# Two dots, others, two dots; one column half of sums, others, the other half

### Which function is being tuned?

```python
def peer(x, w_pq, sub_keys, u_tab, v_tab):
    ...
        best, j = lax.top_k(cand, PEER_TOPK)
        eidx = jnp.take_along_axis(cidx, j, axis=-1).reshape(PEER_BLOCK, PEER_HEADS * PEER_TOPK)
        gate = jax.nn.softmax(best, axis=-1).reshape(PEER_BLOCK, PEER_HEADS * PEER_TOPK)
        u = u_tab[eidx]
        a = jax.nn.gelu(jnp.einsum('td,tkd->tk', xb, u).astype(jnp.float32), approximate=False) * gate
        return jnp.einsum('tk,tkd->td', a.astype(xb.dtype), v_tab[eidx])
```

### What was edited?

Two `yield` statements are added. Ahead of a turn's third dot VectorE's stream gives the time n + 0.29 (the turn's dots stand at n + 0.2), and ahead of the second column half TensorE's stream gives n + SPAN + 0.89 (the turn's sums stand at n + SPAN + 0.7). Pieces of other streams with nominal times between these now stand between the two parts of a turn. No instruction is added, removed or altered, and the semaphores `dotted` and `v_used` are still raised by a turn's last dot and last product.

```diff
@@ -2524,6 +2524,8 @@
                             dve.wait_ge(u_loaded[n % RING_U], FULL * (n // RING_U + 1))
                             for e in range(G):
+                                if e == G // 2:
+                                    yield n + 0.29
                                 ins = dve.tensor_tensor_reduce(out=ub[n % RING_U][e][:, :], in0=ub[n % RING_U][e][:, :], in1=xp[:, :],
                                                                scale=1.0, scalar=0.0, op0=ALU.mult, op1=ALU.add,
                                                                accum_out=act_in[:, j * G + e:j * G + e + 1])
@@ -2645,6 +2647,8 @@
                             pe.wait_ge(loaded, FULL * v_uses(n))
                             for c in range(2):
+                                if c:
+                                    yield n + SPAN + 0.89
                                 for e in range(4):
                                     mm = pe.matmul(acc[c][e * NS:(e + 1) * NS, :], Z[:, e, j, :], rows[e][:, c * 512:(c + 1) * 512],
                                                    start=(j == 0), stop=(j == V_TURNS(t) - 1))
```

### Where does the old version spend its time?

The page is one execution under the profiler, slowest core; times in us unless marked ns, Lnnn a source line. Parts: engine busy times, 40 slices in busy tenths (PEclk is TensorE's granted clock), DMA queues, the critical chain, the costliest instruction groups (busy, mean ns, idle before and its releaser), DMA issues.

```text
span 5257.5 us, 53206 instructions
## 1 busy us (share of the span) xinstructions
PE 3284.3 (62%) x16918; PEld 1708.0 (32%) x16918; DVE 2504.6 (48%) x6026; ACT 591.8 (11%) x1574; POOL 2111.9 (40%) x2221
## 2 busy tenths in 40 slices
PE   6699646797788557876856666666633263333334
PEld 3355335576667333322322222222211041100000
DVE  2011334545114667656555566555575554456520
ACT  1000122322001000000002111211200010000000
POOL 0000100100000235656665555555565555567766
PEclk8899877898899779987977778787865556656667
DMA  5912533201444688999999999999999999999999
GB/s 195 316 58 73 196 114 105 74 24 44 168 154 170 249 338 318 411 406 411 414 404 395 366 381 356 373 364 357 363 375 391 380 412 413 415 401 409 395 375 364
DMA packets 579444, 1567.68 MB, mean 298 GB/s; under 512 B 72537, under 2 KB 241721, under 8 KB 577322
## 3 DMA queue, kind: packets, MB, share of 16 engines
q0 software_dynamic: 305664, 1110.68, 54.1%
q1 hardware_dynamic: 218586, 351.88, 19.2%
q10 hardware_dynamic: 54960, 102.27, 5.7%
HBM read 1495.59 MB, written 117.67 MB: 307 GB/s over the span
## 4 chain that ended last, share of the span: by engine, by line
DMA 20%; PE 19%; DVE 15%; POOL 9%; issue 7%; SPq 2%; ACT 1%; ACTq 0%; DVEq 0%; POOLq 0%
DMA peer_ub<-in_peer_u,peer_eid 12%; DVE peer_ub L2527 10%; POOL peer_ub L2409 5%; PE peer_acc L2649 5%; PE peer_bank L2101 4%; POOL peer_vb L2428 3%; DMA peer_vb<-in_peer_v,peer_eidT 3%; PE peer_bank L1237 2%; SPq L1545 2%; DMA peer_arena<-in_cache_dil 1%; PE peer_bank L2129 1%; PE peer_psc L1252 1%; DMA peer_arena<-in_w_out 1%; PE peer_bank L2153 1%; PE peer_psc L1249 1%
## 5 line engine op out<-in xcount | busy, mean ns | idle before, releaser
L2527 DVE CUSTOM_DVE_ANT_0 peer_ub<-peer_ub,peer_xp 128x1024 f32<-128x1024 f32 x1056 | 1225.5, 1216 | 681.5 <-DMA peer_ub<-in_peer_u,peer_eid 639.6
L2409 POOL DMA_INDIRECT peer_ub<-in_peer_u,peer_eid x1024 | 994.8, 971 | 1350.4 <-DVE peer_act_in L2527 714.0
L2649 PE MATMUL peer_acc<-peer_vb,peer_Z 128*32 128x512 f32 x4000 | 746.7, 886 | 844.6 <-DMA peer_vb<-in_peer_v,peer_eidT 844.3
L2428 POOL DMA_INDIRECT peer_vb<-in_peer_v,peer_eidT x1000 | 972.5, 972 | 454.7 <-issue 276.8
L2649 PEld LDWEIGHTS peer_acc<-peer_vb,peer_Z 128*32 128x32 f32 x4000 | 138.1, 143 | 1302.5 <-DMA peer_vb<-in_peer_v,peer_eidT 956.3
L268 PE MATMUL proj_acc<-w_in,xT 128*128 128x436 f32 x1152 | 426.8, 534 | 44.0 <-DMA w_in<-in_w_in 40.7
L2101 PE MATMUL peer_bank<-peer_arena 128*128 128x256 f32 (+1 forms) x1152 | 354.0, 461 | 83.3 <-issue 54.5
L1237 PE MATMUL peer_bank<-ident,peer_arena 128*128 128x128 f32 x1024 | 217.5, 319 | 198.1 <-DVE peer_arena L1422 151.0
L268 PEld LDWEIGHTS proj_acc<-w_in,xT 128*128 128x128 f32 x1152 | 220.8, 192 | 249.6 <-issue 244.6
L2101 PEld LDWEIGHTS peer_bank<-peer_arena 128*128 128x128 f32 x1152 | 222.6, 195 | 207.7 <-issue 187.0
L488 POOL TENSOR_TENSOR lat_ytmp<-lat_y,lat_ytab 128x192 f32<-128x192 f32 x36 | 21.3, 591 | 642.7 <-DMA lat_ytab<-in_rope_dil 640.6
(11 more groups left out here) (406 smaller groups left out, 4124.7 us busy)
## 6 DMA issues: line engine op xcount, KB each, us to landing
peer_arena<-in_gate_blocks SPq DMA_DIRECT2D x72, 512.0 KB, 3.5
peer_arena<-in_cache_mla ACTq DMA_DIRECT2D x256, 144.0 KB
peer_arena<-in_cache_mla SPq DMA_DIRECT2D x256, 144.0 KB
out<-in_cache_dil ACTq DMA_DIRECT2D x8, 4088.0 KB, 84.5
peer_arena<-in_query_blocks SPq DMA_DIRECT2D x48, 512.0 KB
peer_arena<-in_cache_dil SPq DMA_DIRECT2D x144, 128.0 KB, 16.9
peer_ub<-in_peer_u,peer_eid POOLq DMA_INDIRECT x1024
peer_vb<-in_peer_v,peer_eidT POOLq DMA_INDIRECT x1000
```

Of the source, the lines that this page charges most:

```text
L2409: pool.indirect_dma_start(ub[n % RING_U][e][:, :], None, a.peer_u, bass.IndirectOffsetOnAxis(ap=at, axis=0)).then_inc(u_loaded[n % RING_U] ...
L2428: pool.indirect_dma_start(rows[e][:, :], None, a.peer_v, bass.IndirectOffsetOnAxis(ap=eidT[t % 2][:, token:token + 1], axis=0)).then_inc(l ...
L2527: ins = dve.tensor_tensor_reduce(out=ub[n % RING_U][e][:, :], in0=ub[n % RING_U][e][:, :], in1=xp[:, :], scale=1.0, scalar=0.0, op0=ALU.mu ...
L2649: mm = pe.matmul(acc[c][e * NS:(e + 1) * NS, :], Z[:, e, j, :], rows[e][:, c * 512:(c + 1) * 512], start=(j == 0), stop=(j == V_TURNS(t) - 1))
```

### How fast was the old version?

| what | value |
|---|---|
| time, median of 3 | 5248.82 us (5246.76 to 5261.54) |
| profiled execution, its own time | 5259.14 us |
| its span | 5257.5 us |
| DVE busy | 2504.6 us, 48% |
| PE busy | 3284.3 us, 62% |
| POOL busy | 2111.9 us, 40% |
| dots, DVE L2527 | 1056, mean 1216 ns, first at 1768.5 us |
| sums, PE L2649 | 4000 from the `v` buffers, mean 886 ns |
| gathers | 1024 of `u` (mean 971 ns on POOL), 1000 of `v` (972 ns) |

### What did the forecast say?

Gathers were taken to bound most of the expert stage, compute waits the latent attention. VectorE's split at 15 to 20 us, TensorE's at zero and the rest about nothing gave 5249 - 17 = 5232 us, range 5180 to 5288 us.

### Faster or slower?

The edit saved 1.2% of the run time.

| what | before | after |
|---|---|---|
| time, median | 5252.4 us (4 runs, 5246.76 to 5261.54) | 5188.98 us (4 runs, 5184.15 to 5194.44) |
| ratio to before | | 0.9878, 95% interval 0.9859 to 0.9897 |
| span of the profiled execution | 5257.5 us | 5192.8 us |
| turns 90 to 165 (latent attention) | 1098.2 us | 1042.6 us |
| turns 166 to 205 (window attention) | 532.3 us | 522.0 us |

The kernel became 63 us faster, 1.2%. The last three rows come from the starts of the first dots of turns 90, 166, 206 and 263 in the two traces. Turn 90 itself starts at 2771.7 us before and at 2772.2 us after, so nothing was gained ahead of it: 56 us come from the 76 turns of the latent attention, 10 us from the window attention, and nothing from the rest. How much faster a kernel is said to be is taken from its ratio to before, which can differ by a few us from the difference of the two medians.

A forecast was written before the change was run, and what follows sets the result against it.

The forecast's parts named there:

- the gathers bound the rest: Expert stage on either side of the latent attention: DMA share 1.03 at 400 and 410 GB/s, so reordering gives about nothing.
- the compute chain bounds the latent attention: Latent attention, 368 GB/s: compute waits, POOL 182.7 us for the last dot, TensorE 96.5 and 51.1 us for key copies.
- TensorE's split counts at zero: Sums of `v`: transposes pass half of them, roughly 1 us per turn, `v` buffers held a little longer; counted at zero.
- VectorE's split gives 15 to 20 us: Latent attention's dots: some 35 pieces fall into the gap, half on the chain with 1 us net each, 15 to 20 us.
- The other side: Piece between dots waits for TensorE, delaying the last dot: 0.3 us on half of 260 turns, 40 us more, 5289 us.
- The prediction's own example: Copy at 3010.00 us behind four dots, TensorE idle 5.53 us; a copy put between the pairs comes 2.4 us earlier.

### Why the time fell by almost four times as much as predicted

Predicted were 17 us less, 5232 us, and measured 63 less, 5188.98 us. The direction was right. The time lies within the predicted range of 5180 to 5288 us, but only 9 us above its lower end, so it is the width of the range that held it and not the sum.

A turn is the unit of the expert work: GpSimd gathers into four `u` and four `v` buffers, VectorE takes four dots, which free the `u` buffers, and TensorE takes eight products, which free the `v` buffers.

The main cause: while the sample's latent attention runs, the kernel is held by a chain of short steps that passes between TensorE and VectorE (transpose, copy, score, reduce), and each engine's fixed order made that chain stand behind the expert work's long blocks, four dots (4.6 us) on VectorE and eight products (1.9 us at a granted clock of 1.0, 3.6 us at 0.5) on TensorE. The change lets other work pass between the second and the third dot and between the two halves of the products. Letting steps of the chain pass in the middle of these blocks took 56 us off the 76 turns of that stage (1098.2 to 1042.6 us), of 63 us in all. With both splits in these turns alone the kernel took 5190.85 us, with both everywhere 5188.98 us, and without any 5252 us. In these 76 turns the granted clock was 0.79 before and 0.80 after, and 0.79 with the split of the dots alone, which was 36 us shorter there, so the clock is not the cause.

**That the gathers bound the rest and about nothing would be gained there: right but for the window attention.** The first turn of the latent attention starts within 0.5 us of its old time, the last 57 turns take 660.3 and 660.0 us, and from 4200 us to 4700 us the rate is 410 GB/s in both kernels. The 40 turns of the window attention in between became 10 us shorter, their rate going from 398 to 407 GB/s. The Trainium skill, "HBM Reference", section "Specifications (TRN2)", says that a core streaming alone measures about 425 GB/s and is bounded by its DMA engines; the 410 to 412 GB/s of the traces lie just below it.

**That the compute chain bounds the latent attention: right.** With the dots alone cut in pairs the stage was 36 us shorter, though a piece in the gap can only hold the turn's last dot back and so frees no buffer sooner within a turn. Halving the length of the dots there, with nothing reordered, made the kernel 70 us faster and raised the rate from 366 to 395 GB/s. In such a stage a DMA share of 0.99 is no proof that transfers are the bound: the share was 1.03 once the rate rose. The Trainium skill, "PSUM — Partial Sum Buffer", section "Engine vs sequencer instructions", says that VectorE's and ScalarE's queues are strictly first in, first out and that matrix products complete in program order. The traces agree: a copy of turn 106, whose place behind four dots was not changed, ran only behind them and made TensorE idle 5.53 us in both kernels.

**That TensorE's split counts at zero: wrong, and this is the step that failed.** The prediction saw that transposes pass half of the sums, roughly 1 us per turn, and then wrote it off against the later release of the `v` buffers. It stated no reason why the two should cancel. With the split of the sums alone the kernel was 33 us faster (ratio 0.9937, 0.9917 to 0.9957), 25 us of it in the latent turns. 74 of those 76 turns have a piece between the halves; what stood in it fed VectorE, whose wait for transposes fell from 240.4 to 213.3 us over the run, and the dots came sooner, so that in 700 us of the stage GpSimd's wait for them fell from 172.1 to 116.2 us. The cost that was set against it was real but smaller: GpSimd's wait for the `v` buffers rose from 61.9 to 108.5 us.

**That VectorE's split gives 15 to 20 us: the mechanism right, the size too small.** The count was good: 35 pieces were expected, and 35 of 76 turns have something between the pairs. The net gain was not: half of the pieces on the chain at 1 us each was assumed, 0.5 us a piece. With the split of the dots alone the latent turns were 36 us shorter, 1.0 us for each such turn, and the whole kernel 46 us faster (29 to 62 by its interval). TensorE's wait for the key copies fell from 151.0 to 124.0 us. In turn 109, which can be followed, the copy came 2.28 us sooner after the turn's first dot and TensorE's idle time fell from 2.22 to 0.37 us, 1.85 us for one piece. The prediction's own example, the copy of turn 106, was not one of those moved.

**The other side, a piece in the gap that holds back the last dot: it did not come about.** The prediction put this at 40 us the other way. GpSimd's wait for the last dot fell over the whole run from 714.0 to 582.3 us. It was 689.2 us with the dots split alone and 576.6 us with the sums split alone, so the relief came from TensorE's part. The longest of the stage's blocks of four dots, pieces in the gap included, grew only from 4.65 to 6.32 us.

Is it the cut or the order? Both. With the whole blocks moved to the later place and nothing cut the kernel was 34 us faster, about half. The cut is worth the other half: the intervals of the ratio, 0.9915 to 0.9956 for the later blocks and 0.9859 to 0.9897 for the cut ones, do not meet. TensorE and VectorE waited for each other no longer with the late, whole blocks than with the cut ones, but GpSimd waited longer for the `v` buffers, 105.6 against 74.1 us in 700 us. The Trainium skill, "Perfetto Trace Analysis", section "Optimizing Scalar/DVE Operations", says that when VectorE is not saturated but causes bubbles on other engines, breaking up its instructions may let work complete sooner. Here VectorE was busy 59% of the time (409.82 of 700 us of that stage), and what was parted was a block of instructions, each of them left whole.

What stays open: how much of the gain of the late, whole blocks belongs to each engine; whether the earlier release of the `v` buffers is all that the cut adds to it; and by what path the window attention's turns became 10 us shorter. No run isolates these.

### What carries over to other kernels?

Where several streams are merged into one fixed program for each engine, price a long block by what stands behind it and not by its engine's busy share. Look for the stage in which no wait for transfers is among the longest, and there count how many steps of the other streams a cut would let through on each engine, not on one alone. A block that is cut on one engine shortens the waits of the others: the cut on VectorE took 27 us off TensorE's waits for copies, and the cut on TensorE 27 us off VectorE's waits for transposes. Such a gain ends where the next bound begins. Here the stage's rate rose no further than 395 GB/s even with half of the dots' work left out, and waits for transfers grew to 64.4 us in 700; that transfers are the bound there is likely but not shown.

### What did the runs show of the hardware?

The DMA share of 700 us of the stage (0.99 at 366 GB/s, 1.03 at 389 and 395 GB/s) moved much less than its rate, so the share alone did not tell a stage that had 8% left from one at its limit; the rate beside a neighbouring stage's 410 GB/s and the near absence of waits for transfers (0.5 us for TensorE's sums) did. The reordering left the lengths of single instructions as they were: a dot has a mean of 1216 ns before and after, the issue of a gather of `u` 971 and 973 ns. The eight products of one turn's sums took 1.92 us where the granted clock was 1.00 of 2.4 GHz and 3.64 us where it was 0.50, the level of 1.2 GHz. Both are in the trace of the kernel before:

```profile
2908.72 1.92 PE L2649 MATMUL peer_acc<-peer_vb,peer_Z 128*32 128x512 f32 x16
3599.11 3.64 PE L2649 MATMUL peer_acc<-peer_vb,peer_Z 128*32 128x512 f32 x16
```
